# Streaming conformer-like layer on 8 cores: reciprocal of memory attention's softmax sums on VectorE, cache pass-through in group 3, new interleaving

### Which function is being tuned?

```python
def mem_attn(hn, mk, mv, wq, wo):
    B, T, _ = hn.shape
    q = (hn @ wq).reshape(B, T, MEM_HEADS, MEM_HEAD_DIM)          # 4 heads x 256
    s = jnp.einsum('bqhd,bmhd->bhqm', q, mk).astype(jnp.float32) * (MEM_HEAD_DIM ** -0.5)
    p = jax.nn.softmax(s, axis=-1).astype(mv.dtype)
    o = jnp.einsum('bhqm,bmhd->bqhd', p, mv).reshape(B, T, MEM_HEADS * MEM_HEAD_DIM)
    return o @ wo
...
        k_all = jnp.concatenate([cache_attn_k[l], k], axis=1)
        v_all = jnp.concatenate([cache_attn_v[l], v], axis=1)
...
        s_k.append(k_all[:, T:])
        s_v.append(v_all[:, T:])
        s_c.append(u_ext[:, T:])
```

### What does the change do?

The two ScalarE activations of `mD` (Ln from PSUM into `tC`, then Exp with scale -1 in place) give way to one VectorE reciprocal that reads the sums from PSUM and writes `tC`. The semaphore of `mD` counts one event a head, not two, and the PSUM bank of the sums is released when the reciprocal is done. Step `pass` moves from behind group 0's memory attention to ahead of group 3's attention, on SyncE. The lists of TURNS are written anew for all engines. In group 0, the order of TensorE's steps from the first `mS` to the first `wo2` is as before, with no step of the MLP among them; in group 3 too, where one `up` or `dn` step stands with most heads. In groups 1 and 2 other `up`, `dn` and transposing steps stand among the heads.

```diff
@@ -103,7 +103,7 @@
     "xsp": {"d_sp": 1},
     "mq": {"mq_ps": 1, "mq": 1},
     "mS": {"mS_ps": 1, "mP": 1},
-    "mD": {"mD_ps": 1, "mD": 2},
+    "mD": {"mD_ps": 1, "mD": 1},
     "mO": {"mO_ps": 1, "mO": 1},
     "up": {"up_ps": 1, "relu": 1, "hid": 1},
     "dn": {"dn_ps": 1},
@@ -326,7 +326,7 @@
     steps += only(HALO, "gb", "ga", "ush", "ust", "usp") + only(HALO, "k") + only(HALO, "v", "v1")
     steps += only(SAMPLE, "gb", "ga", "u32", "q", "k", "kt", "v", "vt", "uo")
     steps += [("ckT", t) for t in range(4)] + [("cmT", mt) for mt in range(2)] + [("cuT",)]
-    steps += attention_and_conv(0) + mixer_tail([0, SAMPLE]) + memory_attention([0, SAMPLE]) + [("pass",)]
+    steps += attention_and_conv(0) + mixer_tail([0, SAMPLE]) + memory_attention([0, SAMPLE])
     for g in range(1, 4):
         finish = ends(g - 2) if g >= 2 else []
         if finish:
@@ -336,6 +336,8 @@
             steps += [x]
             if finish and n % 4 == 3:
                 steps += finish.pop(0)
+        if g == 3:
+            steps += [("pass",)]
         steps += [("xl", g, ti) for ti in range(4)] + attention_and_conv(g) + mixer_tail([g]) + memory_attention([g])
     for piece in ends(2) + ends(3):
         steps += piece
@@ -370,102 +372,99 @@
@@ TURNS @@
-    "PE": [(4, 8), (0, 23), (4, 3), (0, 2), (4, 2), (0, 2), (4, 3), (0, 1), (4, 2), (3, 8), (4, 3), (0, 3), (4, 2),
...
-    "SP": [(0, 52), (5, 24), (0, 11), (3, 16), (0, 83), (3, 7), (0, 193), (2, 3), (0, 34), (2, 11), (0, 57), (2, 2),
-           (0, 50), (2, 3), (0, 18), (2, 6), (0, 5), (2, 2), (0, 3), (2, 2), (0, 114), (2, 22)],
+    "PE": [(4, 8), (0, 23), (4, 3), (0, 4), (4, 4), (0, 1), (4, 1), (0, 3), (4, 2), (0, 2), (4, 3), (3, 8), (0, 1),
...
+    "SP": [(0, 52), (5, 24), (0, 11), (3, 16), (0, 83), (3, 7), (0, 192), (2, 3), (0, 34), (2, 11), (0, 57), (2, 2),
+           (0, 50), (2, 3), (0, 18), (2, 3), (0, 5), (2, 3), (0, 3), (2, 2), (0, 2), (2, 2), (0, 113), (2, 22)],
@@ -1439,18 +1438,6 @@
                 activation(out=mprobs(g)[:, h, mt, :], in_=PA.of["mS", g, h, mt][:, 0:n], func=AF.Exp,
                            scale=1.0 / 16).then_inc(*up("mP", g, h, mt))
 
-            def mD(g, h):
-                n = GROUPS[g].n
-                act.wait_ge(*at("mD_ps", g, h))
-                if PREV["mO", g, h, 0]:
-                    act.wait_ge(*at("mO", *PREV["mO", g, h, 0][1:]))
-                if g == 3:
-
-                    act.wait_ge(*emptied(1, 3))
-                activation(out=tC[:, 0:n], in_=PA.of["mD", g, h][:, 0:n], func=AF.Ln).then_inc(*up("mD", g, h, i=0))
-                act.wait_ge(*at("mD", g, h, i=0))
-                activation(out=tC[:, 0:n], in_=tC[:, 0:n], func=AF.Exp, scale=-1.0).then_inc(*up("mD", g, h, i=1))
-
             def up_(g, c, j):
                 n = GROUPS[g].n
                 act.wait_ge(*at("up_ps", g, c, j))
@@ -1479,7 +1466,7 @@
 
             part = {"eb": eb, "na": na, "mkc": mkc, "mkt": mkt, "mvt": mvt, "q": q, "k": k, "kt": kt, "kc": kc, "v": v, "gb": gb,
                     "uo": uo, "S": S, "AN": AN, "cpx": cpx, "cpA": cpA, "cpB": cpB, "cpC": cpC, "cpD": cpD, "pn": pn,
-                    "mq": mq, "mS": mS, "mD": mD, "up": up_, "dn": dn, "ckT": ckT, "cmT": cmT, "cuT": cuT}
+                    "mq": mq, "mS": mS, "up": up_, "dn": dn, "ckT": ckT, "cmT": cmT, "cuT": cuT}
             for step, *key in taken("ACT"):
                 if step in part:
                     part[step](*key)
@@ -1812,10 +1799,19 @@
                     dve.wait_ge(*at("nx", g, ti, w))
                 tt(out=x, in0=x, in1=src, op=ALU.add).then_inc(*up("pnx", g, ti, w))
 
+            def mD(g, h):
+                n = GROUPS[g].n
+                dve.wait_ge(*at("mD_ps", g, h))
+                if PREV["mO", g, h, 0]:
+                    dve.wait_ge(*at("mO", *PREV["mO", g, h, 0][1:]))
+                if g == 3:
+                    dve.wait_ge(*emptied(1, 3))
+                nc.vector.reciprocal(out=tC[:, 0:n], in_=PA.of["mD", g, h][:, 0:n]).then_inc(*up("mD", g, h))
+
             def mO(g, h, dc):
                 n = GROUPS[g].n
                 dve.wait_ge(*at("mO_ps", g, h, dc))
-                dve.wait_ge(*at("mD", g, h, i=1))
+                dve.wait_ge(*at("mD", g, h))
                 tt(out=mix(g)[:, 2 * h + dc, 0:n], in0=PA.of["mO", g, h, dc][:, 0:n], in1=tC[:, 0:n],
                    op=ALU.mult).then_inc(*up("mO", g, h, dc))
 
@@ -1835,7 +1831,7 @@
 
             part = {"const": const, "vrs": vrs, "ebd": ebd, "ebm": ebm, "na": na, "nt": nt, "mkt": mkt, "mvt": mvt, "kc": kc, "v1": v1, "vt": vt, "ush": ush, "ust": ust,
                     "q": q, "ga": ga, "u32": u32_, "S": S, "PV": PV, "AN": AN, "ANT": ANT, "cv": cv, "cvo": cvo, "cvs": cvs, "cpA": cpA, "cpB": cpB, "cpC": cpC,
-                    "cpD": cpD, "cpT": cpT, "pn": pn, "mO": mO, "dn": dn}
+                    "cpD": cpD, "cpT": cpT, "pn": pn, "mD": mD, "mO": mO, "dn": dn}
             for step, *key in taken("DVE"):
                 if step in part:
                     part[step](*key)
```

More of the change, by code:

```diff
@@ L372 @@
 TURNS = {
[35 rows of a table removed]
-    "ACT": [(4, 9), (0, 21), (4, 1), (0, 1), (4, 2), (0, 1), (4, 5), (0, 1), (3, 4), (4, 7), (0, 12), (5, 3), (0, 1),
[29 rows of a table removed]
-    "DVE": [(0, 7), (4, 11), (0, 18), (4, 2), (0, 2), (4, 4), (0, 1), (4, 1), (3, 6), (4, 1), (3, 1), (4, 1), (3, 1),
[30 rows of a table removed]
[35 rows of a table added]
+    "ACT": [(4, 9), (0, 23), (4, 8), (0, 7), (4, 2), (0, 2), (4, 1), (0, 1), (4, 2), (3, 4), (4, 2), (0, 1), (5, 4),
[28 rows of a table added]
+    "DVE": [(0, 7), (4, 9), (0, 18), (4, 3), (0, 1), (4, 2), (0, 1), (4, 1), (0, 1), (4, 2), (0, 2), (4, 2), (0, 2),
[28 rows of a table added]
 }
```

### What did one profiled run look like?

How to read it: one execution, slowest core, us unless ns; L and a number is a source line. 1 busy time by engine, 2 the same in 40 slices (tenths; PEclk the granted TensorE clock), 3 DMA queues, 4 the chain that set the end, 5 groups by cost and what they waited for, 6 DMA issues and landing times.

```text
span 1120.0 us, 20970 instructions; the slowest of 8 cores (1113.9 to 1120.0 us)
## 1 busy us (share of the span) xinstructions
PE 1015.2 (91%) x6876; PEld 521.4 (47%) x6876; DVE 584.2 (52%) x926; ACT 678.2 (61%) x1515; POOL 88.2 (8%) x150
## 2 busy tenths in 40 slices
PE   3899867997899799999899989999998999999996
PEld 1355634543455345444446544444464544444442
DVE  4453888724626663543624787167457753372004
ACT  4666677743678845653466886556568772665334
POOL 1101100110001010001000000000000000000000
PEclk9999969998899999999999999999999999999998
DMA  9999988799799839969993333537982334268431
GB/s 200 208 234 118 140 178 191 161 185 227 153 198 206 254 74 242 248 199 215 319 297 122 114 114 117 203 110 243 283 279 88 113 120 168 109 199 289 153 111 75
DMA packets 58536, 203.16 MB, mean 181 GB/s; under 512 B 10370, under 2 KB 13232, under 8 KB 45216
## 3 DMA queue, kind: packets, MB, share of 16 engines
q0 software_dynamic: 38208, 145.94, 52.1%
q1 hardware_dynamic: 20224, 55.90, 16.6%
HBM read 190.10 MB, written 49.48 MB: 214 GB/s over the span
## 4 chain that ended last, share of the span: by engine, by line
PE 69%; ACT 9%; DVE 7%; issue 7%; DMA 6%; SPq 2%; ACTq 0%; DVEq 0%; POOL 0%; POOLq 0%
PE p_PB L899 20%; PE p_PB L1155 15%; PE p_PA L905 10%; PE p_PA L899 10%; PE p_PA L1055 2%; DMA s_ring<-wts 2%; PE p_PA L1018 2%; PE p_PA L1155 2%; PE p_PT L954 2%; SPq L1928 2%; DMA kout<-s_tC 1%; ACT s_P L1323 1%; PE p_PA L1035 1%; PE p_PB L905 1%; DMA s_U<-s_ustage 1%
## 5 line engine op out<-in xcount | busy, mean ns | idle before, releaser
L899 PE MATMUL p_PB<-s_hnB,s_ring 128*128 128x512 bf16 x1024 | 238.4, 387 | 4.8 <-DVE s_acc L1834 3.4
L1155 PE MATMUL p_PB<-s_ring,s_hid 128*128 128x512 bf16 x896 | 209.2, 383 | 2.6 <-ACT s_hid L1463 1.7
L899 PEld LDWEIGHTS p_PB<-s_hnB,s_ring 128*128 128x128 bf16 x1024 | 100.4, 99 | 121.5 <-issue 14.3
L1461 ACT ACTIVATE s_tCB<-p_PB 128x512 f32<-128x512 f32 (+1 forms) x160 | 82.2, 514 | 87.9 <-PE p_PB L899 84.2
L1155 PEld LDWEIGHTS p_PB<-s_ring,s_hid 128*128 128x128 bf16 x896 | 86.6, 99 | 100.9 <-issue 8.0
L899 PE MATMUL p_PA<-s_UV,s_ring 128*128 128x512 bf16 x544 | 124.2, 386 | 4.7 <-DMA s_ring<-wts 1.8
L905 PE MATMUL p_PA<-s_ring,s_mixT 128*128 128x512 bf16 x512 | 115.1, 380 | 2.3 <-DVE s_xt L1813 1.3
L1834 DVE TENSOR_TENSOR s_acc<-s_acc,p_PB 128x512 f32<-128x512 f32 x84 | 56.9, 683 | 114.8 <-PE p_PB L1155 114.8
L1463 ACT ACTIVATE s_hid<-s_tCB 128x512 bf16<-128x512 f32 x128 | 80.6, 630 | 12.3 <-ACT s_tCB L1461 0.8
L2021 POOL DMA_DIRECT2D s_ring<-copies x76 | 40.2, 529 | 585.9 <-PE p_PB L899 207.9
L899 PEld LDWEIGHTS p_PA<-s_UV,s_ring 128*128 128x128 bf16 x544 | 53.3, 99 | 68.9 <-issue 9.8
(11 more groups left out here) (245 smaller groups left out, 1402.1 us busy)
## 6 DMA issues: line engine op xcount, KB each, us to landing
s_ring<-copies POOLq DMA_DIRECT2D x76, 1024.0 KB, 7.4
s_ring<-wts POOLq DMA_DIRECT2D x34, 1024.0 KB, 22.4
copies<-s_ring POOLq DMA_DIRECT2D x27, 1024.0 KB, 20.4
s_xt<-xh SPq DMA_DIRECT2D x16, 512.0 KB, 12.2
y<-s_acc SPq DMA_DIRECT2D x14, 512.0 KB, 6.1
s_xs<-xh SPq DMA_DIRECT2D x12, 512.0 KB, 7.6
s_gbc<-gpost SPq DMA_DIRECT2D x12, 512.0 KB, 11.7
y<-s_xt SPq DMA_DIRECT2D x12, 512.0 KB, 3.9
```

The source lines that it names most:

```text
L899: m = mm(out[:, 0:n], lhsT=w[:, kc, oc * 128:(oc + 1) * 128], rhs=src[:, kc, c0:c0 + n], start=(kc == 0), stop=(kc == 7))
L1155: m = mm(out[0:r, :], lhsT=hidden(g)[:, (8 * c + kc) % 12, ti * 128:ti * 128 + r], rhs=w[:, kc, :], start=(kc == 0 and (c == 0 or not whol ...
L1461: activation(out=tCB[:, 0:n], in_=PB.of["up", g, c, j][:, 0:n], func=AF.Relu).then_inc(*up("relu", g, c, j))
```

### What were the times without the change?

| | |
|---|---|
| measured times, us | 1125.59, 1170.27, 1124.09 (median 1125.59) |
| profiled execution, us | 1121.13 |
| span of its slowest core (core 7), us | 1120.0 |
| spans of the 8 cores, us | 1113.9 to 1120.0 |
| granted TensorE clock, cores | 0.965 to 0.971 |
| PE busy | 1015.2 us (91%), 6876 matmuls |
| ScalarE (ACT) busy | 678.2 us (61%) |
| VectorE (DVE) busy | 584.2 us (52%) |
| chain that ended last | PE 69%, ACT 9%, DVE 7%, issue 7%, DMA 6% |

### Did it help?

New time over old: 1.0267, so slower.

| | before | after |
|---|---|---|
| measured times, us | 1125.59, 1170.27, 1124.09, 1256.06 | 1154.5, 1150.42, 1154.2, 1153.02 |
| median, us | 1147.93 | 1153.61 |
| span of the slowest core in the profile, us | 1120.0 | 1153.4 |
| PE / ACT / DVE busy, us | 1015.2 / 678.2 / 584.2 | 1027.5 / 655.6 / 639.7 |

The kernel after takes 1.0267 times as long as before, 95% interval [1.0246, 1.0288]: about 29 us more on 1125 us.

What follows compares the result with a forecast made beforehand. The prediction took TensorE (91% busy) as main limit, waiting in group 0 on the loop over tC. Group terms of about +13 us, against perhaps -5 us elsewhere, gave 1132 us, range 1112 to 1148.

Steps and rivals of the forecast that it cites:

- The direction and the loop: Memory attention: TensorE waits for the loop over tC, which the reciprocal lengthens in group 0; about +13 us over all groups.
- The price of the reciprocal: VectorE's 128x512 reciprocal from PSUM in memory attention: about 2.5 us as the likelier case, 0.7 us if the extra is fixed.
- Group 0, +5 us: Group 0's memory attention, no MLP filling TensorE: loop from 2.80 to 4.0 us a head, +5 us.
- Group 3, +4 us: Group 3's memory attention: TensorE's fill as before covers about 3 us a head, so +4 us.
- Groups 1 and 2, +2 us each: Their memory attention: MLP steps hide most of the loop, VectorE also has norms and accumulation; some 2 us each.
- The rest, -5 us: Outside the loop: ScalarE relieved of 20 us, cache copy moved from a DMA-busy stretch, new turns; together perhaps -5 us.

### Why was the prediction wrong: the reciprocal was sized too short and its loop was taken as hidden?

The forecast was 1132 us, within 2% of before, made up of +5 us in group 0, +2 us each in groups 1 and 2, +4 us in group 3 and -5 us for everything else; measured were 1153.61 us, 1.0267 times before [1.0246, 1.0288]. **The main cause is the 3.36 us that VectorE takes for one 128x512 reciprocal, in a loop that TensorE waits on.** With Ln and Exp on ScalarE put back and everything else of the change kept, the kernel took 1113.07 us, so the reciprocal costs 40.5 us; with a 0.69 us VectorE copy in its place, same waits, it took 1113.06 us, so it is the duration and not the engine. A group's stretch is below the time from its first softmax-sum matmul to the first matmul of its output projection; without the reciprocal those of groups 0 to 3 took 19.8, 14.7, 16.4 and 14.0 us on the slowest core.

- *The direction and the loop* were right: slower, through the loop over the one buffer `tC`, reciprocal and two multiplications a head. What else stands in that loop in groups 1 and 2 was missed.
- *The price of the reciprocal* was estimated at 2.5 us, from reciprocals of 4 columns that took 176 ns, 14 ns more than a copy's slope would give. It is 3.36 us: 6.2 ns a column from 258 ns at 16 columns and 3355 ns at 512. Taken back to 4 columns this slope leaves 177 - 4 x 6.2 = 152 ns of fixed time, not the copy's 158 ns; an error of some 6 ns in the fixed part is 1.5 ns a column over 4 columns, and 0.8 us over 512. The small instruction told "more than a copy", and little about how much.
- *Group 0, +5 us.* With the reciprocal in group 0 and the sample alone the kernel took 1.0041 times before [1.0024, 1.0058], 4.6 us. The number came out by luck, through misses that cancel: the loop grew from 2.80 to 4.85 us a head and not to 4.0, which made the four large heads 7.7 us longer; the sample's heads of 16 columns, which the forecast left out, became 0.9 us shorter (258 ns for the reciprocal, 184 and 215 ns for Ln and Exp); and of the 6.9 us left some 2 us seem to have been taken up later.
- *Group 3, +4 us.* Its stretch grew by 6.9 us, from 14.0 to 20.9 us. The mechanism was right, and the term too small by the price: 4.85 us a head against a forecast of 4.0, with TensorE's fill of about 3.
- *Groups 1 and 2, +2 us each: the step that failed.* Their stretches grew by 16.2 and 13.0 us on the slowest core, 29 us of 42.5 (medians of eight cores: 14.4 and 11.9 us of 40.1). The prediction took the MLP blocks between the heads as cover. They are cover only while TensorE and VectorE run side by side. Here TensorE waited for the PSUM bank that the reciprocal held, then made its block; VectorE then waited for that block, as its accumulation stood ahead of the next reciprocal in the list. Reciprocal (3.35 us), the two matmuls that waited for its bank (about 1 us with the hand-over), MLP block (3.6 us) and accumulation (0.7 us) came one after the other, 8.3 to 8.7 us a head against 3.0 us with Ln and Exp. With the reciprocal moved ahead of the accumulation the heads of group 1 came 4.85 to 5.2 us apart and the kernel took 1143.71 us, about 10 us less.
- *The clock*, which the prediction left out: with those waits the granted clock of the stretch was 0.78 in group 1 and 0.83 in group 2 on the slowest core, where it was 1.00 without the reciprocal, and an MLP block of eight matmuls took 3.6 us and not 1.89 us. About the same matmuls were busy 6.5 and 4.9 us longer. Only a part of this is in the 16.2 and 13.0 us: with the reciprocal and the old turns, group 2 took 27.9 us on cores that kept 1.00 and 30.3 us on the one with the lowest clock, 0.83, against 15.1 us before. So the clock adds about 2.4 us of 15.2 there, and the waits the rest.
- *The rest, -5 us.* It was -12 us: with the reciprocal undone the kernel took 0.9891 times before [0.9867, 0.9915]. With the cache copy put back as well it was 0.9861 [0.9822, 0.9899], so the new turns win it and the moved cache copy nothing that shows. Between the memory attentions, TensorE stood idle 40.5 us before and 28.7 us with the new turns alone. ScalarE's relief has no part in these 12 us, as Ln and Exp were back on it; and with the VectorE copy in place of the reciprocal, which frees ScalarE of the same work, the time stayed at 1113.06 us. That equality is itself a sum: group 0 became 4.1 us shorter by the shorter loop, groups 1 and 2 4.6 us longer together.

The sum by what was measured: +40.5 us for the reciprocal, -12 us for the new turns, +29 us in all.

The Trainium skill, page "VectorE: DVE Perf Modes", section "First, the fixed hardware budget", says that Reciprocal runs as an iterative divide in hardware with a repeat count of 8. That a column costs several times a plain one agrees with the trace, 6.2 ns against 1.0 ns; a factor of 8 doesn't show. The same page gives VectorE a clock of 0.96 GHz, by which 6.2 ns would be an estimated 6 cycles a column.

### What carries over to other kernels?

Don't take an instruction's price at 512 columns from its price at 4: the fixed part hides the slope; time it once at the size that is used, or bound it widely. Before counting work between two steps as cover for a wait, follow both engines' lists: a PSUM bank that is held longer, and an accumulation ahead of the long instruction, turn cover into a serial loop. A step that moves to another engine also waits for its turn there: the 0.69 us copy won 4.1 us in one group and lost 4.6 us in two others. Where a change brings a new order as well, time each part alone; here a good one (-12 us) hid in a bad one (+40.5 us).

### What did the runs show of the hardware that was not expected?

A VectorE reciprocal of f32 from PSUM takes 177 ns at 4, 258 ns at 16 and 3355 ns at 512 columns, where a copy of 512 takes 691 ns and Ln and Exp on ScalarE together 1.23 us. At 16 columns it is the other way round: 258 ns against 184 and 215 ns for Ln and Exp. And TensorE's clock fell with the waits, but not alike everywhere: on the slowest core the stretch of group 0 was granted 0.59 of full speed, where with Ln and Exp it had 0.77 (two matmuls of 512 columns took 1.06 us at the lower level of 1.2 GHz in place of 0.59 us), those of groups 1 and 2 0.78 and 0.83 in place of 1.00, while group 3 kept 1.00 with TensorE busy for 14.94 of 20.90 us. The same instructions were granted different clocks on different cores: in group 3 four cores kept 1.00 and four had 0.92, in group 1 they had 0.78 to 0.88.
